# Reordered copies, spread vector work and a row-wise exchange of token groups in a two-group MLP kernel

## What was changed

Seven edits:

1. In the chunk gating (SGU) the last eight modulation blocks, one per head before, come two per head in the last four heads.
2. ScalarE's copy of bank 12 into bank 22 comes before the square of tile 11; in a plain block the copy for the next block comes before all squares.
3. Plain blocks take other PSUM banks; the first one opens banks 3 and 5 with one matmul and one copy in place each.
4. The token sums of group 1 are made in halves over eight blocks instead of whole over four.
5. The statistics and rows of `y0` start one block earlier, and the 16 rows go 2, 4, 4, 4, 2 over five blocks instead of 6, 5, 5 over three.
6. Four rows of `xA` are reloaded as soon as these four have been stored, instead of all after all 16 stores.
7. The first block of the last product is plain (64 matmuls, no sums) instead of seven products on their own.

```diff
-    late_sgu = late[sum(LATE_MODS) + 16:]
+    late_sgu = [[]] * 4 + [late[sum(LATE_MODS) + 2 * h + 16:sum(LATE_MODS) + 2 * h + 18] for h in range(4)]
...
-    ALONE = ("f2", 1, 3, 0)
-    STAT0 = ("f1", 1, 0, 2)
-    Y0_ROWS = (range(0, 6), range(6, 11), range(11, 16))
+    STAT0 = ("f1", 1, 0, 1)
+    Y0_ROWS = (range(0, 2), range(2, 6), range(6, 10), range(10, 14), range(14, 16))
 
     def plain(x):
-        return x[0] == "f1" and x[2:] == (0, 0)
+        return x[0] == "f1" and x[2:] == (0, 0) or x == ("f2", 1, 3, 0)
...
     def bank_of(x, tile):
+        j = place[x] % 2
         if plain(x):
-            return {"12": 2, "22": 3, "11": 4, "21": 5}[tile]
-        j = place[x] % 2
+            return {"12": j, "22": 6, "11": 4 + j, "21": 2 + j}[tile]
...
# TensorE, the SGU
-                mod_block(*late_sgu[h])
+                for v, k in late_sgu[h]:
+                    mod_block(v, k)
...
# TensorE, a plain block
+                    if x[0] == "f1":
+                        rhs = h2[x[1]][c][:, t * HALF:(t + 1) * HALF]
+                    else:
+                        rhs = a_raw[a_index(x, c // 2)][:, c % 2, t * HALF:(t + 1) * HALF]
+                        if c == 14 and n % 2 == 0:
+                            for i in "12":
+                                fb, fu = bk.of(last_f1(x), i + tile[1])
+                                E.wait_ge(bk.free[fb], fu)
+                    i = E.matmul(ps(b, HALF), lhsT=w[:, c, js * 128:(js + 1) * 128], rhs=rhs, start=c == 0, stop=c == 15)
                 i.then_inc(bk.full[b], 1)
-                if n == 0 and x[1] == 0:
-                    stat_tile("x1", 0, 0)
-                    stat_tile("x1", 1, 6)
+                if n == 0 and x[:2] == ("f1", 0):
+                    stat_tile("x1", 0, 7)
+                    stat_tile("x1", 1, 1)
+
+                    for o_ in (2, 4):
+                        e = open_bank(o_ + 1, x, "columns", o_)
+                        E.matmul(ps(e, HALF), lhsT=w[:, 0, 0:128], rhs=h2[0][0][:, 0:HALF], start=True, stop=True).then_inc(bk.full[e], 1)
                 if n == 1:
                     begin(nxt)
...
# ScalarE, a plain block
-                square_max(x, "12")
-                square_max(x, "22")
+                if p is None:
+                    for o_ in (2, 4):
+                        b = await_bank(x, "columns", o_)
+                        E.activation(out=ps(b, HALF), in_=ps(b, HALF), func=AF.Identity).then_inc(bk.free[b], 1)
                 copy_bank(nxt, "11", "21", "P1")
-                square_max(x, "11")
-                square_max(x, "21")
+                if x[0] == "f1":
+                    for tile in ("12", "22", "21", "11"):
+                        square_max(x, tile)
+                else:
+                    for tile in ("11", "22", "21", "12"):
+                        stat_y(g, *stat_order(x, tile))
                 copy_rest(nxt)
                 continue
...
# ScalarE, another block
             if nxt:
                 copy_bank(nxt, "11", "21", "P1")
+            copy_bank(x, "12", "22", "P5")
             if x[0] == "f1":
                 square_max(x, "11")
-            copy_bank(x, "12", "22", "P5")
-            if x[0] == "f1":
                 max_square(x, "22")
                 max_square(x, "21")
...
# VectorE
-            if x[:3] == ("f2", 0, 3) and x[3] < 4:
-                h2_sums(1, (("T1", "T3", "T2", "T4")[x[3]],))
+            if x[:3] == ("f2", 0, 3):
+                h2_sum(1, ("T1", "T3", "T2", "T4")[x[3] // 2], 4 * (x[3] % 2), 4 * (x[3] % 2) + 4)
...
                 if x[1] == 0:
-                    h2_sums(0, ("T1", "T3", "T2", "T4"))
-                rows_between(x)
+                    for nm in ("T1", "T3", "T2", "T4"):
+                        h2_sum(0, nm)
                 maximum(x, "11")
                 maximum(x, "21")
+                rows_between(x)
                 square_sums(x)
...
# the sync queue
+        def reload(i):
+            E.wait_ge(y0_out[i], 64)
+            for f in range(4 * i, 4 * i + 4):
+                E.dma_start(out=xA[:, f, :], in_=x1s[f]).then_inc(xr_in[1][f], 16)
+
         for f in range(16):
             E.wait_ge(y_done.h, y_done.at(0, f, 0))
-            E.dma_start(out=y_own[f * 128:(f + 1) * 128, 0:GRP], in_=xA[:, f, :]).then_inc(y_out, 16)
-        E.wait_ge(x1_out, 256)
-        E.wait_ge(y_out, 256)
-        for f in range(16):
-            E.dma_start(out=xA[:, f, :], in_=x1s[f]).then_inc(xr_in[1][f], 16)
+            E.dma_start(out=y_own[f * 128:(f + 1) * 128, 0:GRP], in_=xA[:, f, :]).then_inc(y0_out[f // 4], 16)
+            if f == 0:
+                E.wait_ge(x1_out, 256)
+            if f % 4 == 3 and f > 3:
+                reload(f // 4 - 1)
+        reload(3)
```

More of the change, by code:

```diff
@@ L338, in emit @@
     y_out = dma_sem("y_out")
+    y0_out = [dma_sem(f"y0_out{i}") for i in range(4)]
     const_set = sig("const_set")
@@ L482, in next_quad @@
         j = place[x] + 1
-        return stream[j] if j < len(stream) and not plain(stream[j]) and stream[j] != ALONE else None
+        return stream[j] if j < len(stream) and not plain(stream[j]) else None
     def before(x):
@@ L772, in raw_ready @@
         def raw_ready(x, tile):
-            if x[0] == "f2" and x[3] == 0:
+            if x[0] == "f2" and (x[3] == 0 or plain(before(x))):
                 fb, fu = bk.of(last_f1(x), tile)
@@ L796, in quad @@
             nxt = next_quad(x)
-            if x == ALONE:
-                begin(x)
-                begin_rest(x)
             b, _ = bk.take(bank_of(x, "21"), x, "21")
@@ L827, in quad_plain @@
             w = take(key_of(x))
-            E.wait_ge(h2_done.h, h2_done.at(x[1], 15, 1 if x[1] == 0 else 0))
-            for n, (tile, js, t) in enumerate((("12", 0, 1), ("22", 1, 1), ("11", 0, 0), ("21", 1, 0))):
+            if x[0] == "f1":
+                E.wait_ge(h2_done.h, h2_done.at(x[1], 15, 1 if x[1] == 0 else 0))
+            order = ("12", "22", "11", "21") if x[0] == "f1" else ("11", "21", "22", "12")
+            for n, tile in enumerate(order):
+                js, t = int(tile[0]) - 1, int(tile[1]) - 1
                 b = open_bank(bank_of(x, tile), x, tile)
                 for c in range(16):
-                    i = E.matmul(ps(b, HALF), lhsT=w[:, c, js * 128:(js + 1) * 128], rhs=h2[x[1]][c][:, t * HALF:(t + 1) * HALF],
-                                 start=c == 0, stop=c == 15)
-                i.then_inc(bk.full[b], 1)
-                if n == 0 and x[1] == 0:
-                    stat_tile("x1", 0, 0)
-                    stat_tile("x1", 1, 6)
+                    if x[0] == "f1":
[7 more added lines that the diff above has]
+                    i = E.matmul(ps(b, HALF), lhsT=w[:, c, js * 128:(js + 1) * 128], rhs=rhs, start=c == 0, stop=c == 15)
+                i.then_inc(bk.full[b], 1)
+                if n == 0 and x[:2] == ("f1", 0):
[4 more added lines that the diff above has]
+                        E.matmul(ps(e, HALF), lhsT=w[:, 0, 0:128], rhs=h2[0][0][:, 0:HALF], start=True, stop=True).then_inc(bk.full[e], 1)
                 if n == 1:
@@ L1183, in act @@
             if plain(x):
-                if x[1] == 0:
+                if p is None:
                     stat_tile("x1", 0)
                     stat_tile("x1", 1)
-                elif p:
+                else:
                     square_max(p, "12")
-                square_max(x, "12")
-                square_max(x, "22")
+                if p is None:
+                    for o_ in (2, 4):
+                        b = await_bank(x, "columns", o_)
+                        E.activation(out=ps(b, HALF), in_=ps(b, HALF), func=AF.Identity).then_inc(bk.free[b], 1)
                 copy_bank(nxt, "11", "21", "P1")
-                square_max(x, "11")
-                square_max(x, "21")
+                if x[0] == "f1":
+                    for tile in ("12", "22", "21", "11"):
+                        square_max(x, tile)
+                else:
+                    for tile in ("11", "22", "21", "12"):
+                        stat_y(g, *stat_order(x, tile))
                 copy_rest(nxt)
                 continue
-            if x == ALONE:
+            copy_bank(x, "21", "12", "P6")
+            if p[0] == "f1" and not plain(p):
                 square_max(p, "12")
[L1198 to L1203, removed]
+            elif p[0] == "f2" and p[2] == 3 and not plain(p):
                 stat_y(p[1], *stat_order(p, "12"))
@@ L1599, in square_sums, with h2_sum @@
                 token_sum(nm, asum, x, done, out, raw)
-        def h2_sums(g, names):
+        def h2_sum(g, nm, lo=0, hi=8):
             x = ("f1", g, 0, 0)
             def rows_(i, t):
-                return h2all[i][:, :, g * GRP + t * HALF:g * GRP + (t + 1) * HALF]
+                return h2all[i][:, lo:hi, g * GRP + t * HALF:g * GRP + (t + 1) * HALF]
             def done(tile):
@@ L1619, in done @@
                         E.wait_ge(bk.full[fb], fu)
```

(25 more changed lines are left out.)

## The computation

```python
shift1, scale1, gate1, shift2, scale2, gate2 = _modulation(cond, p['w_ada'], p['b_ada'])
h = _rmsnorm(x, p['norm1_g']) * (1.0 + scale1) + shift1
proj = h @ p['w_in']                                   # (B, L, D_IN)
...                                                    # RG-LRU group -> rg_out
uv = jax.nn.gelu(proj[..., 2 * D_RG:])
ch_out = _chunk_sgu(uv[..., :D_CH], uv[..., D_CH:], p['sgu_w'], p['sgu_b'], n_chunks)
mix = jnp.concatenate([rg_out, ch_out], axis=-1) @ p['w_out']
x = x + gate1 * mix
h2 = _rmsnorm(x, p['norm2_g']) * (1.0 + scale2) + shift2
ff = jnp.square(jax.nn.relu(h2 @ p['w_ff1'])) @ p['w_ff2']
x = x + gate2 * ff
...
y = _rmsnorm(x, final_g)                               # for both token groups of the batch
```

## Where the time went without the edit

| what | value |
| --- | --- |
| time, median of 3 (lowest to highest) | 2097.04 us (2096.9 to 2098.08) |
| time of the profiled execution | 2099.45 us |
| its span on the slowest core (all cores) | 2097.8 us (2087.1 to 2097.8) |
| TensorE matmul busy | 1930.5 us (92%) |
| VectorE busy | 1378.5 us (66%) |
| ScalarE busy | 844.8 us (40%) |
| granted TensorE clock, mean | 0.961 |
| weights' DMA queue, share of 16 engines | 63.0% |

### One profiled run, no edit

One profiled execution on the slowest core, in us unless ns is written; L12 is line 12 of the kernel. 1 busy time (PEld: TensorE's weight loads), 2 busy tenths in 40 slices (PEclk: granted clock), 3 DMA queues, 4 the chain that ended last, 5 costly groups with the idle time before them and its releaser, 6 DMA issues.

```text
span 2097.8 us, 37329 instructions; the slowest of 8 cores (2087.1 to 2097.8 us)
## 1 busy us (share of the span) xinstructions
PE 1930.5 (92%) x12597; PEld 1165.3 (56%) x12664; DVE 1378.5 (66%) x2261; ACT 844.8 (40%) x1465; POOL 126.9 (6%) x243
## 2 busy tenths in 40 slices
PE   6775979999999999899999999999969999999995
PEld 5552435556575666456666666655535666666553
DVE  2444887997603457887666666678856666666666
ACT  3327867887311222242342432434422432532431
POOL 0001100010000000000000000000000000000000
PEclk9886989999999999999999999999989999999997
DMA  9989585676966987466666666666697777776653
GB/s 229 251 186 170 100 138 101 119 133 114 159 131 117 220 192 162 92 115 114 112 119 121 114 114 116 121 106 116 140 226 157 121 116 114 115 119 119 119 102 124
DMA packets 52745, 286.01 MB, mean 136 GB/s; under 512 B 6096, under 2 KB 9296, under 8 KB 26192
## 3 DMA queue, kind: packets, MB, share of 16 engines
q0 software_dynamic: 34416, 224.15, 63.0%
q1 hardware_dynamic: 18144, 59.48, 8.6%
HBM read 488.85 MB, written 18.89 MB: 242 GB/s over the span
## 4 chain that ended last, share of the span: by engine, by line
PE 78%; DVE 9%; DMA 7%; issue 4%; ACT 2%; DVEq 0%; ACTq 0%; SPq 0%; POOL 0%; POOLq 0%
PE ps L768 47%; PE ps L524 12%; PE ps L757 7%; PE ps L655 4%; PE ps L584 2%; DMA xso<-x_own 2%; DVE xA L1519 1%; PE ps L859 1%; DMA y_own<-xA 1%; DMA w_ff<-w_ff 1%; DMA xso<-x_oth 1%; PE ps L542 1%; PE ps L646 1%; DMA w_v<-w_v 1%; DMA w_ada<-w_ada 1%
## 5 line engine op out<-in xcount | busy, mean ns | idle before, releaser
L1149 ACT ACTIVATE ps<-ps 128x384 f32<-128x384 f32 x369 | 175.6, 476 | 430.3 <-PE ps L768 429.7
L768 PE MATMUL ps<-h2T,w_ff 128*128 128x384 bf16 x1488 | 264.3, 327 | 4.0 <-DVE w_ff L1553 4.0
L1660 DVE SCALAR_TENSOR_TENSOR xA<-ps,modT,xA 128x384 f32<-128x384 f32 (+2 forms) x308 | 158.2, 531 | 157.6 <-PE ps L768 76.2
L768 PE MATMUL ps<-aT,w_ff 128*128 128x384 bf16 x1424 | 253.4, 327 | 6.0 <-DMA w_ff<-w_ff 2.8
L768 PEld LDWEIGHTS ps<-h2T,w_ff 128*128 128x128 bf16 x1488 | 145.7, 98 | 101.6 <-issue 6.7
L768 PEld LDWEIGHTS ps<-aT,w_ff 128*128 128x128 bf16 x1424 | 139.3, 98 | 100.9 <-issue 10.4
L768 PE MATMUL ps<-aS,wS 128*128 128x384 bf16 x976 | 181.1, 329 | 13.9 <-DVE wS L1560 13.9
L768 PE MATMUL ps<-h2S,wS 128*128 128x384 bf16 x992 | 182.7, 328 | 6.5 <-ACT ps L1149 6.5
L1132 ACT ACTIVATE aT<-ps 128x384 bf16<-128x384 f32 x256 | 124.8, 489 | 106.0 <-DVE ps L1628 79.9
L1635 DVE TENSOR_TENSOR ps<-ps,rest 128x384 f32<-128x384 f32 x124 | 69.2, 566 | 116.9 <-PE ps L768 67.2
L768 PEld LDWEIGHTS ps<-aS,wS 128*128 128x128 bf16 x976 | 96.2, 99 | 78.7 <-issue 16.7
(11 more groups left out here) (178 smaller groups left out, 3031.2 us busy)
## 6 DMA issues: line engine op xcount, KB each, us to landing
w_ff<-w_ff POOLq DMA_DIRECT2D x128, 1024.0 KB, 8.5
w_ada<-w_ada POOLq DMA_DIRECT2D x48, 1024.0 KB, 15.4
w_out<-w_out POOLq DMA_DIRECT2D x16, 1024.0 KB, 12.0
xso<-x_own SPq DMA_DIRECT2D x6, 2048.0 KB, 20.0
xso<-x_oth SPq DMA_DIRECT2D x4, 2048.0 KB, 24.7
xA<-x_res SPq DMA_DIRECT2D x16, 384.0 KB, 31.0
xB<-x_res SPq DMA_DIRECT2D x16, 384.0 KB, 33.6
x1s<-xB SPq DMA_DIRECT2D x16, 384.0 KB, 3.6
```

Of the source, the lines that this page charges most:

```text
L768: i = E.matmul(ps(b, HALF), lhsT=aop(x, an)[:, k, :], rhs=bop(x, bn, k), start=first and k == 0, stop=k == 7, skip_group_check=not first)
L1149: i = E.activation(out=ps(b, HALF), in_=ps(bank_of(x, frm), HALF), func=AF.Identity)
L1660: i = E.scalar_tensor_tensor(out=x_, in0=ps(b)[:, a - o_:a - o_ + n_], scalar=ec(modT, 5, f, e), in1=x_, op0=ALU.mult, op1=ALU.add)
```

## A guess before measuring

The prediction took TensorE as the bound in the touched stretches and summed holes in its row, with the slow matmuls behind them, to about 33 us gained: 2064 us, 8 times in 10 between 2055 and 2075.

## On the chip

The edit saved 0.51% of the run time.

The changed kernel takes 2086.36 us (median of five) where the kernel before, on the same chip, took 2096.9: ratio 0.9949, 95% interval 0.9937 to 0.9961. That is 10.5 us faster, a third of the 33 us that were forecast, and above the range (2055 to 2075).

A forecast was written before the change was run, and what follows sets the result against it.

The forecast's parts named there:

- the modulation blocks: Gating: moved behind the second half of v, they end the 3.6 us wait for w_v and its slow clock; 6 us.
- other side: 1490 to 1590 us and second half of gating: starved weight loads eat all 33 us, about 2103 us; slower 0.01.
- The exchange of token groups: Group 0 to group 1: rows replaced four at a time return before needed, ending TensorE's 13.9 us wait; 14 us.
- the finished rows: Stretch with five rows per block: three such blocks lose about 6 us, four rows still overfill one; 2 us back.
- about 2 us given back: Exchange of token groups: loss to weights sharing the DMA engines with stores and reloads, about 2 us.
- The token sums: Behind the weight sums: their share of the 9.9 us is about 2 us, and halves fit; 2 us.
- the last product: Its start: 3.79 us of waiting and 2.5 us of slow matmuls go, eight more matmuls (1.3 us) come; 5 us.
- The first block: 6.51 us wait behind squares needing modulated rows: two products run before it, the next still waits; 3 us return.
- the copies: Bank copies placed ahead of squares; 1 us gained.

## Afterwards

### Why the prediction was wrong

The direction was right. The size was not: 33 us were forecast, 10.5 measured. The main cause is that the hole behind the reloaded rows was only the visible part of a stretch in which the DMA engines had no time left. Filling it turned the wait into others behind the same engines: with the rows' transfers nearly empty the stage took 152.6 us, with them 169.5. The second cause, of about the same size, is that the modulation blocks were moved to where their loads came too late: a stage that was to become 6 us shorter became 5.5 us longer (4.7 without a block of 0.8 us that moved into it).

The prediction named both as its other side: loads starved between 1490 and 1590 us and in the second half of the gating. It counted that only as a whole that would have to eat all 33 us, with a chance of 0.01 to be slower, and took 2 us for it in the sum. What came was the part between, some 23 us.

**The exchange of token groups (forecast 14 us, and 2 for the finished rows; measured 3.5 for both).** The prediction took the 13.9 us wait for the reloaded residual rows and the slow matmuls behind it as gained once rows were exchanged four at a time, less "about 2 us given back" to weight loads. That step failed. Between 1490 and 1600 us the 16 DMA engines of core 0 were busy for 0.89 of the time before the change and 0.90 after it. The 13.9 us were also those of the slowest core; four of the eight waited under 7. In the mean of the eight, waits for the rows and for weights were 9.9 and 3.7 us before, and are 0 and 13.3 after: the sum stayed. On core 0 TensorE now waits 17.1 us for weights in five places, and loads land after 13.1 us (median) instead of 9.2. When the stores and reloads moved 2% of their bytes and all else stayed, the waits fell to 2.0 us, landing to 9.1 us, the DMA share to 0.65, and the kernel from 0.9949 to 0.9842 of the time before, about 22 us, and this stage from 169.5 to 152.6: that is what the rows cost, where the sum had 2. The stage was then 20.4 us shorter than before the change, so the holes were there to be gained, and the DMA time was what the sum left out. When all stores had to land before the first reload, the kernel took 0.9937 of the time before, the same as with the exchange by fours within the measurement. So the exchange by itself brought nothing that can be measured in the kernel's time, and 2.6 us in its stage (169.5 instead of 172.1). The time was there in the rows that the prediction quoted: the window of 1520 to 1530 us, in the finished rows, has a DMA share of 1.06, and it was read for TensorE alone.

The Trainium skill, page "DMA: Bandwidth & Descriptors", section "Issuing engines are not separate DMA queues", says that transfers started by the sync and gpsimd engines run on the same 16 DMA engines and interleave. The trace agrees: weights go through one queue and rows through another, and on core 0 a weight load in company takes 13.1 us where it takes 9.1 with the rows nearly empty.

**The modulation blocks (forecast 6 us faster, measured 5.5 us slower in their stage).** The prediction saw that the 3.6 us wait for the second half of v, with slow matmuls behind it, would go when four of the eight modulation blocks moved behind it. The wait went. But the four loads were not priced where they went: the stretch from the second half of v to the output projection grew from 91.5 to 101.8 us. On core 0 the windows of the changed kernel show the DMA engines idle while v is multiplied, and full when the moved loads are wanted (before, the same windows had shares of 1.01 and 0.83):

```profile
580.00:590.00 10.00, 10.00 (x94) 8.96 (x92) 0.00 (x0) 1.79 (x3) 0.00 (x0) 1.00 0.00 0
640.00:650.00 10.00, 10.00 (x84) 5.29 (x81) 3.99 (x6) 1.19 (x2) 1.58 (x3) 1.00 1.02 163
```

The queue could not use the idle time, as the timeline of its issues shows; the next load went out only after TensorE had finished with a weight block:

```profile
595.04 0.53 POOL L1816 DMA_DIRECT2D w_ada<-w_ada  x1 [32.13 <-PE ps L655]
```

With one block per head put back, the stage was 5.9 and 6.0 us shorter in two pairs of traces, and the kernel took 0.9920 of the time before beside 0.9952 for the changed kernel timed next to it (intervals 0.9903 to 0.9937 and 0.9935 to 0.9969, which overlap at their ends). The size of the term was nearly right and its sign wrong.

**The finished rows (forecast 2 us).** Spread over five blocks instead of three, their work on VectorE held TensorE up less, and by more than forecast: its waits for VectorE and ScalarE in this stage, without the long one behind the reload, went from 7.2 to 2.7 us in the mean of the cores. They are 3.3 us with the rows' transfers nearly empty, so waits for weights do not merely hide them. That is more than the 3.5 us that the whole stage gained.

**The token sums and the last product (forecast 2 and 5 us, measured 2.4 and 5.2).** Both were holes that VectorE and the order of work had made, in stretches where the DMA engines had room (a share of 0.63 and 0.62 on core 0 before). The plain block starts in the place where the seven products had to be begun from nothing.

**The first block and the copies (forecast 3 and 1 us, measured 5.5 and 1.0 in their stages).** The mechanism was right: of the 6.5 us wait behind squares that need modulated rows 3.9 are left. Two products now run ahead, and the next one waits for the bank of the square that waits for modulated rows. The timeline of the changed kernel has that wait:

```profile
867.10 2.72 PE L769 MATMUL ps<-h2T,w_ff 128*128 128x384 bf16 x8 [3.88 <-ACT aT L1144]
```

What was too low is the blocks behind it. Between 900 and 950 us TensorE of core 0 was busy for 47.97 us before and is for 50.00 now. Nothing was run to tell which of the edits brought those 2 us; copies ahead of squares are the likely one, and that is argued, not shown.

**The sum.** Of 33 us, 12.5 were missed in the exchange stage and 11.5 in the gating; the rest of the touched stages brought 14.1 instead of 11. That leaves 12.1 us of gain; with 1.2 us from the stage ahead (0.8 of it the modulation block that moved out of it) it is the 13.1 us by which the mean span of the eight cores fell (2092.1 to 2079.0), to rounding. The slowest core gained 10.5.

What stays open is which part of the DMA path is full in the exchange, the engines or the memory behind them; no run separated them. Reloads paced by the blocks that need them kept the DMA share at 0.90 and the time at 0.9937 of before, so a better moment within that stretch is not enough.

### What to carry to other kernels

A wait of the busiest engine is worth its length only if the next resource has time in that stretch: before counting it as gained, read the DMA share of the same window, and where it is near 1.0 count the bytes instead of the wait. Moving loads from one crowded stretch to a later one needs the windows of both, and a look at when the ring can issue them. The cheap test is to keep every wait and shrink the transfers; it tells in one run whether bytes or order are to blame.

### What the runs showed of the hardware

On core 0 a 1,024 KB weight load landed in 9.1 us (median, at most 10.5) with the row transfers nearly empty and in 13.1 us (at most 16.4) beside them. The first kind cost TensorE 2.0 us in all, the second 17.1. The lead explains it: the three long waits of the changed kernel began 8.7 to 12.0 us after the load that they waited for had been issued, and these loads landed after 13.7 to 16.4 us. The cores of one run differ in such a stretch: with the changed kernel the same two products took between 165.5 and 174.7 us on the eight cores, and 151.8 to 155.7 with the rows nearly empty.
